# Feed-forward blocks: one product over both parts of the activations, halves added on VectorE

## The diff under test

For blocks 1 to 10, each rounded weight tile is multiplied by both parts of the activations in one product of 512 moving columns, 256 of the high and 256 of the low part, which now stand side by side (`ffn_hT`). The sum of the low part therefore lands in the other half of the bank; the remainder of the weights still takes 256 columns. Each of gate and up needs two banks for this, and there is one set of four for all blocks, so TensorE waits for VectorE to have taken the previous block's sums. VectorE adds the halves with a copy and an addition (`add_halves`). The first block keeps its 256-column products. In the openings, `keep_clock` (products whose result is not used) runs after the first half of the transposition, VectorE makes the low part directly after the high one, and in ffn00 the order of the first products and of ScalarE's and VectorE's work is another. The last two down blocks have their products in another order.

```diff
+        ffn_hT = nc.alloc_sbuf_tensor_at("ffn_hT", [P, KT, 2, SEQ], F32R, offset=work_at + 4 * S_COLS)
+        f_high, f_low = ffn_hT[:, :, 0, :], ffn_hT[:, :, 1, :]
...
@@ TensorE, transpose_x
+                    if t == 0 and name in ("ffn01", "ffn10", "nsa", "ffn11"):
+                        keep_clock(13 if name == "ffn01" else 7)
...
@@ TensorE, ffn, first block
+                    pe.wait_ge(S.w_low, w.to(S.w_low))
+                    one_pass("gate", 0, f_high, first=True)
+                    one_pass("gate", 1, f_high)
+                    if name == "ffn00":
+                        pe.wait_ge(S.w_high, w.to(S.w_high, 2))
+                        one_pass("up", 0, f_high, first=True)
+                        pe.wait_ge(S.hT_low, w.to(S.hT_low))
+                        one_pass("gate", 0, f_low, last_part=True)
                     else:
+                        pe.wait_ge(S.hT_low, w.to(S.hT_low))
+                        one_pass("gate", 0, f_low, last_part=True)
+                        spread_r()
                         pe.wait_ge(S.w_high, w.to(S.w_high, 2))
+                        one_pass("up", 0, f_high, first=True)
+                    one_pass("up", 0, f_low)
+                    pe.wait_ge(S.w_low, w.to(S.w_low))
+                    one_pass("up", 1, f_high, last_part=True)
+                    if name == "ffn00":
+                        spread_r()
 
                 def wide_sums(b, kind):
 
-                    bank = 4 + 2 * (b % 2) + (kind == "up")
+                    if b > 1:
+                        pe.wait_ge(S.ffn_step, w.to(S.ffn_step, 4 if kind == "gate" else 2))
+                    elif kind == "up":
+                        pe.wait_ge(S.ffn_gated, w.to(S.ffn_gated))
                     pe.wait_ge(S.w_low, w.to(S.w_low))
                     for ft in range(2):
-                        n_ = 0
-                        for part, hx in products():
-                            for k in range(KT):
-                                last = pe.matmul(PS[:, bank, ft * SEQ:(ft + 1) * SEQ],
-                                                 split_cols(b, kind, part)[:, k, ft * P:(ft + 1) * P],
-                                                 hx[:, k, :], start=(n_ == 0), stop=(n_ == 3 * KT - 1))
-                                n_ += 1
+                        bank = 4 + 2 * (kind == "up") + ft
+                        for k in range(KT):
+                            pe.matmul(PS[:, bank, :], split_cols(b, kind, 0)[:, k, ft * P:(ft + 1) * P],
+                                      ffn_hT[:, k, :, :].rearrange("p a s -> p (a s)"), start=(k == 0), stop=False,
+                                      skip_group_check=True)
+                        for k in range(KT):
+                            last = pe.matmul(PS[:, bank, 0:SEQ], split_cols(b, kind, 1)[:, k, ft * P:(ft + 1) * P],
+                                             f_high[:, k, :], start=False, stop=(k == KT - 1), skip_group_check=True)
                     last.then_inc(S.ffn_used, 1)
...
@@ TensorE, last_downs
-                    for c in range(2):
-                        products_of(BLOCKS - 2, 0, c)
+                    for t, c in ((0, 0), (0, 1), (1, 0)):
+                        products_of(BLOCKS - 2, t, c)
...
-                    products_of(BLOCKS - 2, 1, 0)
                     products_of(BLOCKS - 1, 1, 0).then_inc(S.f_done, 1)
...
@@ ScalarE, final (opening of ffn00)
+                    if t == 0:
+                        take_ffn_hT(FFN_GAIN["ffn00"])
                 roots(root, ss, D, S.root_ready)
-                take_ffn_hT(FFN_GAIN["ffn00"])
+                high("ffn00", 0, "up")
+                high("ffn00", 1, "gate")
...
-                high("ffn00", 0, "up")
...
@@ VectorE, ffn
+                def add_halves(o, kind):
+
+                    two = PS[:, 4 + 2 * (kind == "up"):6 + 2 * (kind == "up"), :].rearrange("p f (a s) -> p f a s", a=2)
+                    v.tensor_copy(o, two[:, :, 1, :]).then_inc(S.ffn_step, 1)
+                    v.wait_ge(S.ffn_step, w.to(S.ffn_step))
+                    v.tensor_tensor(o, two[:, :, 0, :], o, ALU.add).then_inc(S.ffn_step, 1)
+                    v.wait_ge(S.ffn_step, w.to(S.ffn_step))
+                    return o
 
                 def follow(b):
                     sF = FB.sF
...
                     v.wait_ge(S.ffn_used, w.to(S.ffn_used))
-                    v.tensor_tensor(sF, sums(b, "gate"), FB.r_wide.unsqueeze(1).to_broadcast([P, 2, SEQ]), ALU.mult) \
-                        .then_inc(S.ffn_gated, 1)
+                    v.tensor_tensor(sF, add_halves(sF, "gate") if b else narrow("gate"),
+                                    FB.r_wide.unsqueeze(1).to_broadcast([P, 2, SEQ]), ALU.mult).then_inc(S.ffn_gated, 1)
                     if b < BLOCKS - 1:
                         low(name, b + 1, "gate" if b else "up")
                     else:
                         low(name, b, "down")
                     v.wait_ge(S.ffn_used, w.to(S.ffn_used))
+                    if b:
+                        add_halves(up_sum, "up")
                     v.wait_ge(S.ffn_silu, w.to(S.ffn_silu))
-                    v.tensor_tensor(sF, sums(b, "up"), sF, ALU.mult).then_inc(S.ffn_step, 1)
+                    v.tensor_tensor(sF, up_sum if b else narrow("up"), sF, ALU.mult).then_inc(S.ffn_step, 1)
```

More of the change, by code:

```diff
@@ L158, in build @@
         hT_high = nc.alloc_sbuf_tensor_at("hT_high", [P, KT, SEQ], F32R, offset=hT_at)
-        hT_low = nc.alloc_sbuf_tensor_at("hT_low", [P, KT, SEQ], F32R, offset=work_at + 4 * S_COLS)
-        ffn_hid = nc.alloc_sbuf_tensor_at("ffn_hid", [P, 2, 2, 2, SEQ], F32R,
-                                          offset=work_at + 4 * (S_COLS + KT * SEQ))
+        ffn_hT = nc.alloc_sbuf_tensor_at("ffn_hT", [P, KT, 2, SEQ], F32R, offset=work_at + 4 * S_COLS)
+        f_high, f_low = ffn_hT[:, :, 0, :], ffn_hT[:, :, 1, :]
+        ffn_hid = nc.alloc_sbuf_tensor_at("ffn_hid", [P, 2, 2, 2, SEQ], F32R, offset=hT_at)
         ring_r = nc.alloc_sbuf_tensor_at("ring_r", [P, RING, 4096], F32R, offset=ring_at)
@@ L787, in transpose_h, with keep_clock @@
                 pe.wait_ge(S.hT_odd, w.to(S.hT_odd, 2))
+            def keep_clock(n_, bank=0):
+                for _ in range(n_):
+                    pe.matmul(PS[:, bank, :].rearrange("p (s k) -> p s k", s=4), ident_r[:, :],
+                              ident_r[:, :].unsqueeze(1).to_broadcast([P, 4, P]), start=True, stop=True)
             def transpose_x(name, bank):
@@ L1085, in experts @@
                 return past_more
[L1087 to L1091, removed]
             def moe(l):
@@ L1130, in ffn, with one_pass @@
             def ffn(name):
-                def products():
-                    return ((0, hT_high), (1, hT_high), (0, hT_low))
                 def split_cols(b, kind, part):
                     return split[:, buffer_of(b, kind), part, :].rearrange("p (k n) -> p k n", k=KT)
[L1137 to L1141, removed]
-                    else:
+                def one_pass(kind, part, hx, first=False, last_part=False):
+                    for k in range(KT):
+                        if kind == "gate" and first and k % 2 == 0:
+                            odd = (k // 2) % 2
+                            pe.wait_ge(S.hT_odd if odd else S.hT_even, w.to(S.hT_odd if odd else S.hT_even))
+                        for ft in range(2):
+                            last = pe.matmul(PS[:, 2 * (kind == "up") + ft, 0:SEQ],
+                                             split_cols(0, kind, part)[:, k, ft * P:(ft + 1) * P], hx[:, k, :],
+                                             start=(first and k == 0), stop=(last_part and k == KT - 1))
+                    if last_part:
+                        last.then_inc(S.ffn_used, 1)
@@ new lines, in spread_r, with first_sums @@
+                def spread_r():
+                    pe.wait_ge(S.diag_made, w.to(S.diag_made))
+                    for t in range(TT):
+                        last = pe.matmul(PS[:, 7, t * P:(t + 1) * P], ones, FB.sF[:, t, 0:P], start=True, stop=True)
+                    last.then_inc(S.r_wide, 1)
+                def first_sums():
+                    pe.wait_ge(S.w_low, w.to(S.w_low))
[6 more added lines that the diff above has]
+                        one_pass("gate", 0, f_low, last_part=True)
+                    else:
+                        pe.wait_ge(S.hT_low, w.to(S.hT_low))
+                        one_pass("gate", 0, f_low, last_part=True)
+                        spread_r()
@@ L1157, in first_sums @@
-                    last.then_inc(S.ffn_used, 1)
+                        one_pass("up", 0, f_high, first=True)
[4 more added lines that the diff above has]
+                        spread_r()
                 def wide_sums(b, kind):
-                    bank = 4 + 2 * (b % 2) + (kind == "up")
+                    if b > 1:
+                        pe.wait_ge(S.ffn_step, w.to(S.ffn_step, 4 if kind == "gate" else 2))
```

(42 more changed lines are left out.)

## The program it belongs to

```python
SEQ, D_MODEL, D_FF = 256, 1024, 2816

def rms_norm(x, g):
    xf = x.astype(jnp.float32)
    y = xf * lax.rsqrt(jnp.mean(xf * xf, axis=-1, keepdims=True) + EPS)
    return (y * g.astype(jnp.float32)).astype(x.dtype)

def swiglu(x, w_gate, w_up, w_down):
    return (jax.nn.silu(x @ w_gate) * (x @ w_up)) @ w_down

# in each of two layers, twice (before and after the mixer):
f = swiglu(rms_norm(x, g[0]), ffn_w_gate[i, 0], ffn_w_up[i, 0], ffn_w_down[i, 0])
x = x + 0.5 * rms_norm(f, g[1])
```

## The kernel as it stood

| what | value |
|---|---|
| time, median of 3 runs | 2128.64 us (2126.76 to 2135.26) |
| time of the profiled execution | 2128.28 us |
| its span in the profile | 2126.5 us |
| TensorE busy | 2050.9 us, 96% |
| VectorE busy | 874.7 us, 41% |
| ScalarE busy | 694.9 us, 33% |
| share of the chain that ended last: TensorE | 83% |
| of it line 1167 (gate and up products) | 21% |
| of it line 1181 (down products) | 9% |
| granted TensorE clock, 1378.20 to 1541.00 us (blocks of ffn01) | 1.00 |
| granted TensorE clock, 1364.40 to 1378.20 us (opening of ffn01) | 0.84 |
| granted TensorE clock, 1557.00 to 1570.00 us (opening of ffn10) | 0.89 |
| granted TensorE clock, 1930.00 to 1940.00 us (opening of ffn11) | 0.83 |

### Its profile

The page is one execution under the profiler, slowest core; times in us unless marked ns, Lnnn a source line. Parts: engine busy times, 40 slices in busy tenths (PEclk is TensorE's granted clock), DMA queues, the critical chain, the costliest instruction groups (busy, mean ns, idle before and its releaser), DMA issues.

```text
span 2126.5 us, 29241 instructions
## 1 busy us (share of the span) xinstructions
PE 2050.9 (96%) x12345; PEld 1446.3 (68%) x12345; DVE 874.7 (41%) x1244; ACT 694.9 (33%) x966; POOL 16.4 (1%) x30
## 2 busy tenths in 40 slices
PE   8999999999899999999998999899999999899998
PEld 7854444443497444443446999699989988657997
DVE  5831111111376111111116555655575565565555
ACT  5521111111353111111114333433353353454333
POOL 2000000000000000000000000000000000000000
PEclk9999999999999999999999999999999999799999
DMA  8589999999848999999999534545356334505620
GB/s 272 231 374 428 427 429 429 429 429 428 340 159 353 380 427 429 429 429 428 428 428 390 196 127 173 201 155 194 141 216 227 102 129 159 198 1 198 238 99 20
DMA packets 117424, 599.10 MB, mean 282 GB/s; under 512 B 6283, under 2 KB 21867, under 8 KB 92764
## 3 DMA queue, kind: packets, MB, share of 16 engines
q1 hardware_dynamic: 115186, 592.01, 69.5%
q0 software_dynamic: 1888, 5.78, 1.0%
q10 hardware_dynamic: 266, 0.08, 0.0%
HBM read 596.81 MB, written 1.05 MB: 281 GB/s over the span
## 4 chain that ended last, share of the span: by engine, by line
PE 83%; DMA 11%; DVE 4%; ACT 1%; issue 1%; DVEq 0%; ACTq 0%
PE PS L1167 21%; PE PS L1008 16%; PE PS L1181 9%; PE PS L1021 8%; DMA ring<-in_w_expert_up 6%; DMA work<-in_w_expert_up 5%; PE PS L995 4%; PE PS L854 3%; PE PS L1301 2%; PE PS L1154 2%; PE PS L1031 2%; PE PS L906 2%; PE PS L1193 2%; PE PS L1471 1%; PE PS L1048 1%; PE PS L1394 1%
## 5 line engine op out<-in xcount | busy, mean ns | idle before, releaser
L1503 ACT ACTIVATE split<-ring 128x2048 fp32r<-128x2048 f32 x132 | 253.1, 1920 | 410.6 <-PE PS L1167 270.4
L2056 DVE TENSOR_TENSOR split<-ring,split 128x2048 fp32r<-128x2048 f32 x132 | 302.7, 2293 | 170.8 <-ACT split L1503 165.8
L1167 PE MATMUL PS<-hT_high,split 128*128 128x256 f32 x2560 | 329.1, 281 | 0.0
L1167 PEld LDWEIGHTS PS<-hT_high,split 128*128 128x128 f32 x2560 | 316.5, 189 | 2.8
L1008 PE MATMUL PS<-ring,xs 128*64 128x512 f32 x1344 | 301.8, 604 | 12.9 <-DMA ring<-in_w_expert_up 12.9
L1008 PEld LDWEIGHTS PS<-ring,xs 128*64 128x64 f32 x1344 | 99.0, 139 | 209.7 <-issue 198.2
L1021 PE MATMUL PS<-ring,work 128*64 128x512 f32 x672 | 226.6, 595 | 0.0
L1181 PE MATMUL PS<-split,ffn_hid 128*128 128x512 f32 x864 | 202.6, 390 | 0.0
L2319 DVE TENSOR_TENSOR work<-PS,work 128x512 f32<-128x512 f32 x32 | 22.1, 692 | 396.0 <-PE PS L1008 396.0
L1181 PEld LDWEIGHTS PS<-split,ffn_hid 128*128 128x128 f32 x864 | 159.7, 188 | 31.7
L1167 PE MATMUL PS<-hT_low,split 128*128 128x256 f32 x1280 | 178.3, 282 | 0.0
(11 more groups left out here) (333 smaller groups left out, 2140.0 us busy)
## 6 DMA issues: line engine op xcount, KB each, us to landing
ring<-in_w_expert_gate SPq DMA_DIRECT2D x44, 2048.0 KB, 26.0
ring<-in_w_expert_down SPq DMA_DIRECT2D x42, 2048.0 KB, 29.3
ring<-in_w_expert_up SPq DMA_DIRECT2D x40, 2048.0 KB, 26.0
work<-in_w_expert_up SPq DMA_DIRECT2D x24, 2048.0 KB, 26.0
work<-in_w_expert_down SPq DMA_DIRECT2D x22, 2048.0 KB, 27.1
work<-in_w_expert_gate SPq DMA_DIRECT2D x20, 2048.0 KB, 26.4
ring<-in_ffn_w_gate SPq DMA_DIRECT2D x20, 2048.0 KB, 8.7
ring<-in_ffn_w_up SPq DMA_DIRECT2D x20, 2048.0 KB, 9.3
```

The lines of the kernel that those rows point to most:

```text
L1167: last = pe.matmul(PS[:, bank, ft * SEQ:(ft + 1) * SEQ], split_cols(b, kind, part)[:, k, ft * P:(ft + 1) * P], hx[:, k, :], start=(n_ == 0 ...
L1503: return act.activation(o, i, ACT.Copy)
L2056: v.tensor_tensor(at[:, 1], src, at[:, 0], ALU.subtract).then_inc(S.w_low, 1)
```

## Timing with the edit

New time over old: 0.9973, so close to no change.

The changed kernel takes 2124.2 us (median of 20 runs, 2119.64 to 2127.77) where the kernel before takes 2131.75 us (20 runs, 2124.81 to 2135.31, the three ahead of the prediction among them). The ratio is 0.9973, 95% interval 0.9966 to 0.9980: faster by 0.27%, some 6 us (the two medians lie 7.6 us apart), not by the forecast 20. Such an outcome, within 0.5%, had been given a chance of 0.10.

What follows compares the result with a forecast made beforehand. TensorE was taken to bound the feed-forward blocks, without idle time inside one and at clock 1.00. 11.7 us from the blocks plus some 8 us from the openings, nearly 20 us, gave 2109 us, range 2102 to 2119 us.

Steps and rivals of the forecast that it cites:

- one set of four: Blocks: sums are taken nearly 10 us before TensorE wants their banks again, so the single set costs nothing.
- the openings: Starts of the feed-forwards and attention mixer: filled waits and a held clock gain some 8 us together.
- the price of a wide product: Gate and up products: two of 256 columns cost 9.1 ns more than one of 512, 11.7 us over 40 blocks.
- last down products: End of a feed-forward: their new order covers the later hidden values; no separate size given.
- VectorE's additions: Each block: four more operations at 0.69 us, about 2.9 us, mostly falling into VectorE's idle gaps.
- the forecast way to a slower kernel: Blocks: VectorE's longer chain late for single banks, TensorE waiting 1 us in each of 40, 2149 us; slower had chance 0.03.

## Looking back

### Why the prediction was wrong

**What came of the whole.** Forecast were 2109 us, 20 us faster, from two terms: 11.7 us in the blocks and about 8 us in the openings. Measured were 2124.2 us against 2131.75, ratio 0.9973; the direction was right, the size three times too large. The main cause of the measured outcome: the openings brought most of the gain, 6.6 us in the traces, and the wide products, forecast at 11.7 us, only about 2. With the openings alone, and blocks 1 to 10 left as they were, the kernel took 2124.0 us, ratio 0.9975, where the whole change has 2124.2 us and 0.9973; its four feed-forwards, the pooling mixer between them included, were 2.2 us longer than with the whole change, and the attention mixer, the same in both, happened to be 1.8 us shorter. Stages whose code the change leaves alone swing by 1 to 2 us between traces, so the few microseconds here are read stage by stage.

**The step that failed** is the price of a wide product: two narrow products cost 9.1 ns more than one wide one, and 1280 pairs make 11.7 us. The 227.9 ns were read from the down products, a series of 24 with other operands, and were taken as a property of 512 columns. That the change moves the hidden values (`ffn_hid`) to another place in SBUF was put at nothing. The blocks and last down products gave 2.3 us. Per block of 16.85 us the change saved 0.08 us instead of 0.29, and the missing 0.21 us lie in three places that the two traces show:

- The down products, whose code in the blocks is unchanged, went from 227.9 to 233.3 ns: 24 in a block, 0.13 us. In four feed-forwards there are 1056 of them, 5.7 us. The cause is the place of their stationary operand: the change puts the hidden values over `hT` (the area that held the high activations) to make room for the two parts of the activations side by side. Moving them there in the kernel before, with the high activations in their old place, and with no wide product and no addition, gave the same 233.3 ns, and made the kernel slower, 2140.58 us, ratio 1.0064. With all operands back at their old places the changed kernel had 228.8 ns.
- A wide product took 230.2 ns instead of 227.9: 32 in a block, 0.07 us, 2.9 us in all. They come in series of eight after narrow ones, and such a series takes five to seven products to settle at 227 ns. With sixteen in a row the mean fell to 228.8 ns and each of the last three feed-forwards was 0.4 us shorter. It hangs on the operands too: with their moving columns in two distant pieces the wide products took 234 ns and did not settle even in sixteen.
- The remaining narrow products went from 118.5 to 119 ns, 0.02 us a block.

**VectorE's additions: right.** Forecast were 0.69 us each, falling into VectorE's gaps. They took 0.69 us each (four are 2.8 us a block; the forecast said 2.9), VectorE still waited 1.2 to 1.4 us for TensorE ahead of each pair, and TensorE waited nowhere for them inside the loop. The one set of four banks cost nothing either, so the forecast way to a slower kernel (1 us of waiting in each of 40 blocks) did not occur. The last down products, in their new order, had no wait in them.

**The openings: mechanism right in the main, size a little high.** Forecast about 8 us, measured 6.6 us. ffn00 gave 2.56 us of the forecast 2.5, as another pass fills the wait for the low part. In ffn01, ffn10, ffn11 and the attention mixer the filling products held the granted clock: 0.83, 0.91 and 0.90 in the three feed-forward openings before, 1.00 in each after, and 1.00 in the other five traces with filling products too. They gave 1.63, 0.80, 0.55 and 1.04 us; ffn01 was forecast at 2.5 and the others at 1 to 1.5 each. Without them the clock does not fall every time, though. In the kernel before with the hidden values moved and no filling products it fell in the openings of ffn01, ffn10 and the attention mixer, but in ffn11, after the same wait of 2.21 us, it stayed at 1.00, and the opening took 17.14 us against 17.20 us with filling products. So the 0.55 us of ffn11 are not shown to be theirs in every execution. The clock behaves as the Trainium skill has it, page "TensorE: Matmul & The Clock Gate", Part 1: a gate lowers the array's clock according to how busy TensorE has been recently. By that page, the trace agrees here: the first 32 products of ffn01 took 5.93 us after a gap of 3.46 us, and 4.06 us with 13 products in it.

**Not forecast.** The pooling mixer, which the change leaves alone, took 1.0 us longer in the trace, at a granted clock of 0.70 instead of 0.85 in the same stretch. Of the six traces with the new openings five have 24.3 to 25.5 us there (24.7 with the openings alone) and one, with the operands back at their old places, 23.7 us; the two with the old openings have 23.7 us. So the change does not bring it every time, and how often and by what it does is open.

**What stays open.** The place of an operand decides the pitch; which property of the place does is not known. It is not the offset within 128 bytes: with the work area moved to a multiple of 128 bytes, as hT is, the down products took 232.1 ns, no 227. Nor is it the place of the hidden values alone, since the narrow products too went from 118.5 to 119.9 ns when their moving operand moved. The time of that padded kernel, ratio 0.9946, came mostly from the expert layers ahead (ffn00 began at 1133.70 us, 7.1 us earlier than in the changed kernel). A part of that lead is the clock, which ahead of ffn00 stood at its lower level for 10 us there and 20 us in the changed kernel; at the same granted clock of the whole span, 0.990, the padded kernel took 2115.93 and 2116.84 us and the changed one 2119.64 us, and what makes the rest is open.

### What to carry to other kernels

A matmul's pitch belongs to a series with its operands, not to its column count: take it from rows with the same operands at the same places and the same length of series, and where a change merges products, price it at what a series of that length shows. When a change needs memory and moves a tensor to get it, look again at every TensorE series that reads the moved tensor; 5 ns on a thousand products here took back half of what the blocks were forecast to give. And where a gain of a few nanoseconds per product is the aim, compare stretches of the trace rather than whole times: here the untouched expert layers alone moved the start of the stretch by 8.5 us between traces.

### What the runs showed of the hardware

- The pitch of equal products (128x128 weights, 512 moving columns, clock 1.00 in the blocks) takes steady values that depend on operands and neighbours: 227 ns when settled, 233.3 ns with the hidden values over hT (a pattern of four, 231, 235, 233, 234, to the end of each series of 24), 232.1 ns with the work area 96 bytes further on, 234 ns with the moving columns in two distant pieces. None of them came with a wait in the profile, and busy time did not show it: TensorE is 97% busy in the changed kernel, 96% before.
- VectorE's and ScalarE's work beside it hardly matters: the down products had 233.3 ns with the additions (changed kernel) and without them (hidden values moved in the kernel before), and 228.8 ns with the additions and the old places.
- Equal waits did not always lower the clock: after 2.21 us of waiting for x in the opening of ffn11 the granted clock of the opening was 0.90 in the kernel before and 1.00 in the one with the hidden values moved, two kernels with the same products and the same order there, and operands at other places. In the openings of ffn01, ffn10 and the attention mixer it was 0.82 to 0.91 in both, and 1.00 in each of the kernels with filling products in the gap.
- 256 columns took 118.1 to 119.9 ns, depending in the same way on where the operands lie.
- The Trainium skill, page "TensorE: Matmul & The Clock Gate", section "Back-to-back issue gap", gives N / 2.4 + 2.5 ns as the isolated gap of one warm product, about 216 ns for 512 columns, and about 131 ns as the sustained spacing of pairs of weight load and matmul at 512 columns. Here, with a weight load for every product, no series settled below 226 ns; the measurement decides for such series of fp32r products.
